# A hybrid attention, pooling and mixture-of-experts layer: the order of shared-expert requests and rows at the two ends of the tile loop, and softmax exponentials taken head by head from PSUM

## The chip, the core and the metric

The program runs on one core of one Trainium2 chip. The metric is the device time of one launch in microseconds (us), shown as the median of three runs. The profile is of one further execution; its page and its trace give times in us from the first instruction.

## What is computed

One layer over 2048 tokens of width 1024, then a final RMSNorm (cut from the reference; `mod` is a matrix product of the conditioning vector with a 1024 x 6144 matrix, split in six rows):

```python
h = modulate(rmsnorm(x, norm1_g), shift1, scale1)
q, k, v, u = split(h @ w_in)            # 512, 128, 128, 512 columns
a = sink_window_attention(rope(q), rope(k), v, sinks)   # 8 heads of 64, chunks of 64, window of 2 chunks
#   s = q k^T * 64**-0.5;  m = max(s.max(-1), sink);  p = exp(s - m)
#   a = (p / (p.sum(-1) + exp(sink - m))) @ v
p = multiscale_pool(u, pool_w, pool_scale)              # windows of 2, 4, 8, 16, one 128 x 128 matrix each
x = x + gate1 * (concat([a, p]) @ w_out)
h2 = modulate(rmsnorm(x, norm2_g), shift2, scale2)
x = x + gate2 * (routed_experts(h2) + shared_expert(h2))   # 128 experts of width 256, 8 per token
out = rmsnorm(x, final_g)
```

In the very first chunk of 64 queries the keys of the chunk before it don't exist and are masked.

## The kernel before

The program is written out by hand for five engines: TensorE (PE), VectorE (DVE), ScalarE (ACT), GpSimd (POOL) and SyncE (SP, which issues nearly all DMAs). Each engine runs its list in order, and semaphores are the only link between them. It has four stages.

**Start.** The matrix `ada_w` of the conditioning comes in 24 pieces of 1 MB, which PE multiplies in between the first tiles (`between_products`, L1229). The modulation rows that come out are spread over the partitions by PE (`spread`, L1239) and copied out by DVE (`modulation_rows`, L865).

**Tile loop.** There are 16 tiles of 128 tokens, and `tiles` calls every engine's `step(i)` for i from -2 to 17. Tiles 2 to 13 of it are a hardware loop, the rest is written out. Step i is a software pipeline: PE does the scores and output of tile i, the projections of tile i+1 and the router of tile i-1. Within a step PE goes through: transposes of the normed rows `xn` (L1364), scores into PSUM banks B[0] and B[1] (L1389), pool bands into B[7], ranks of tile i-2, the projections (L1421 to L1426), transposes of `h2` (L1364), transposes of the probabilities (L1443, they wait for `v_P`), the pool part of the output product (`out_pool`, L1338 to L1342, it waits for `a_mh` and `v_ml`), the router product (L1461), PV (L1470), transposes of q and k (L1482, L1483), and the rest of the output product (`out_attention`, L1350 to L1359, and `out_pool` once more).

The softmax of a tile goes: DVE scales the scores from PSUM into the tile `sc` in SBUF (L931, L932), takes the maximum (L935), joins it with the sink (L936), subtracts (L937, L938, then `v_sub`). ACT takes the exponentials of the sinks and of all of `sc` in one instruction (L652, L653, then `a_exp`). DVE sums (L975), adds the sink, inverts (L976, L977) and scales `sc` (L978, then `v_P`). On ACT the sum of squares of the next rows (L656), a logarithm and an exponential with a table load each (L659, L660), and the copies out of the projections follow: L663, L664, and L667 (`a_mh`).

DVE normalizes the next-but-one tile's rows `xn` (L1013, L1014) late in its step, and behind it makes the low part of the attention output (L1017, `v_al`).

Between the projections and `out_pool` of step 0 alone, `pool_weights` folds the pool matrices into `w_out`: PE makes eight products (L1330) in three banks in turn, ACT copies the high part (L679), DVE the low part (L995). DVE then folds the gate into the attention rows of `w_out` (L998 for rows 0 and 1, L1000 for rows 2 and 3, `v_fold`) and makes the low part of two (L1009, `v_wl`).

**Shared expert.** It works on the same 16 tiles: `shared(j)` on PE (L1260, L1284) takes `xTs[j % 4]`, which SP loads with `shared_rows(j)` (L448) from what the tile loop stored (L423). DVE writes the result to `yss[j % 2]` (L911, L912, `sh_ys`), and SP stores that (L485, `sh_st`); DVE's j-th waits for the store before the last. The first four turns lie inside steps 15 and 16 of the tile loop.

**Routed experts.** A loop over units of up to two half blocks of 64 rows (L1526, L1533), with the weights of 128 experts, 3 MB each, in a ring of four slots that SP refills (L429, L430, L435) when PE has released one. A last stage adds the two tables and norms.

## Time and profile before

| | us |
|---|---|
| median of 3 runs | 2808.79 (2799.83 to 2815.68) |
| the profiled execution's own time | 2805.8 |
| its span, first to last instruction | 2803.8 |
| PE busy in it | 2651.5 (95%) |
| DVE / ACT / POOL busy | 1439.0 / 840.5 / 806.3 |

The busy times are sums over stages with different limits. The stretch to 180 us is the start, to about 720 us the tile loop, to about 860 us the shared expert, to about 2720 us the routed experts, then the last stage. What an edit is worth is read from the waits of its own stretch.

### The profile page before, as it was taken

To read this page: it belongs to the slowest core of one execution; us is meant where nothing else is said; L and a number is where in the kernel's file an instruction comes from. 1 tells how busy PE (TensorE), PEld (TensorE's weight loads), DVE (VectorE), ACT (ScalarE), POOL (GpSimd) and SP (SyncE) were. 2 spreads that over 40 slices of the span, in tenths; PEclk is the share of its full clock that TensorE was granted. 3 is DMA by queue.
4 is the path that set the end of the run, shared out by engine and by line. 5 is a ranking of instruction groups with operands and counts; after the bars stand their busy time and mean duration, and the time that the engine had idled before them with its cause. 6 is when DMAs were issued, how large, how long until landed. Compare 5 with 4: busy or idle time off the path is not lost.

```text
span 2803.8 us, 46310 instructions
## 1 busy us (share of the span) xinstructions
PE 2651.5 (95%) x13342; PEld 1257.4 (45%) x13343; DVE 1439.0 (51%) x2391; ACT 840.5 (30%) x1304; POOL 806.3 (29%) x460
## 2 busy tenths in 40 slices
PE   4899999999999999999999999999999999999980
PEld 1578777776443333333333333333333333333330
DVE  4578888886433444444444444444444444444335
ACT  3344444443102222222222222222222222222224
POOL 0012222222211333333333233332333233333230
PEclk7999999999999999999999999999999999999995
DMA  8622212114537656879998987989889967879948
GB/s 335 241 76 75 71 64 75 68 68 143 210 110 264 211 172 209 298 249 338 349 343 292 338 299 255 340 287 346 288 296 306 330 200 253 281 239 336 354 107 359
DMA packets 140217, 664.09 MB, mean 237 GB/s; under 512 B 30275, under 2 KB 31172, under 8 KB 87574
## 3 DMA queue, kind: packets, MB, share of 16 engines
q1 hardware_dynamic: 89958, 528.96, 47.7%
q0 software_dynamic: 50224, 134.69, 21.8%
q8 instruction: 19, 0.31, 0.0%
q14 instruction: 16, 0.13, 0.0%
HBM read 569.55 MB, written 127.02 MB: 248 GB/s over the span
## 4 chain that ended last, share of the span: by engine, by line
PE 86%; DMA 6%; DVE 4%; issue 2%; ACT 1%; SPq 1%; another core or an unknown queue 0%; DVEq 0%; ACTq 0%; POOLq 0%
PE PB L1526 36%; PE PB L1533 19%; PE PB L1364 6%; PE PB L1260 4%; DMA arena<-in_w_up_e 3%; PE PB L1421 2%; PE PB L1422 2%; PE PB L1426 2%; PE PB L1284 2%; PE PB L1350 1%; PE PB L1539 1%; DMA arena<-in_ada_w 1%; PE PB L1461 1%; DMA arena<-acc_tab 1%; PE PB L1338 1%
## 5 line engine op out<-in xcount | busy, mean ns | idle before, releaser
L1526 PE MATMUL PB<-arena 128*64 x2528 | 1111.5, 592 | 1.1 <-DVE arena L1142 1.1
L1527 PE MATMUL PB<-arena 128*64 128x512 f32 x2528 | 1111.5, 592 | 0.0
L610 POOL DMA_INDIRECT acc_tab<-arena,rec x157 | 482.0, 3070 | 1160.6 <-DVE rec L1178 796.5
L1526 PEld LDWEIGHTS PB<-arena 128*64 128x64 f32 x2528 | 346.4, 137 | 723.1 <-issue 723.1
L1533 PE MATMUL PB<-arena 128*64 x1264 | 605.2, 601 | 2.7 <-ACT arena L755 2.7
L1534 PE MATMUL PB<-arena 128*64 128x512 f32 x1264 | 605.3, 601 | 0.0
L1139 DVE COPY arena<-arena 128x4096 f32 x160 | 367.6, 2297 | 133.0 <-DMA arena<-in_w_up_e 65.4
L1175 DVE SCALAR_TENSOR_TENSOR arena<-PB,RW,arena 128x512 f32<-128x512 f32 x314 | 221.3, 746 | 271.6 <-PE PB L1534 235.8
L1527 PEld LDWEIGHTS PB<-arena 128*64 128x64 f32 x2528 | 346.5, 137 | 0.0
L568 POOL DMA_INDIRECT rec_tab<-recs,posi x128 | 142.2, 1111 | 626.7 <-DVE recs L960 589.9
L1145 DVE TENSOR_TENSOR arena<-arena,PB 128x256 f32<-128x256 f32 x158 | 96.6, 611 | 400.8 <-ACT arena L746 362.9
L755 ACT COPY arena<-arena 128x2048 f32 x158 | 298.6, 1890 | 0.7 <-issue 0.7
L1533 PEld LDWEIGHTS PB<-arena 128*64 128x64 f32 x1264 | 160.7, 137 | 302.3 <-issue 302.3
L746 ACT ACTIVATE arena<-PB 128x256 f32<-128x256 f32 x158 | 60.7, 384 | 748.9 <-PE PB L1527 748.9
L1142 DVE COPY arena<-PB 128x512 f32<-128x512 f32 x159 | 110.0, 692 | 255.5 <-PE PB L1364 255.4
L1364 PEld LDWEIGHTS PB<-cst,arena 128*128 128x128 f32 x1528 | 166.1, 141 | 142.2 <-issue 136.0
L1364 PE MATMUL PB<-cst,arena 128*128 128x128 f32 x1528 | 207.9, 279 | 9.6 <-DVE arena L1014 8.9
L576 POOL DMA_INDIRECT arena<-h_tab,rec x161 | 170.7, 1060 | 127.4 <-issue 93.9
L749 ACT ACTIVATE arena<-PB 128x512 f32<-128x512 f32 x159 | 95.3, 599 | 369.5 <-PE PB L1364 369.5
L1534 PEld LDWEIGHTS PB<-arena 128*64 128x64 f32 x1264 | 160.8, 137 | 0.0
L752 ACT ACTIVATE arena<-PB 128x256 f32<-128x256 f32 x158 | 60.7, 384 | 245.7 <-PE PB L1534 245.7
L1421 PE MATMUL PB<-WI,XT 128*128 128x512 f32 (+1 forms) x384 | 133.1, 359 | 0.7 <-DVE arena L924 0.4
(277 smaller groups left out, 2627.4 us busy)
## 6 DMA issues: line engine op xcount, KB each, us to landing
arena<-in_w_gate_e SPq DMA_DIRECT2D x128, 1024.0 KB
arena<-in_w_up_e SPq DMA_DIRECT2D x128, 1024.0 KB
arena<-in_w_down_e SPq DMA_DIRECT2D x128, 1024.0 KB
arena<-in_ada_w SPq DMA_DIRECT2D x24, 1024.0 KB, 9.3
arena<-in_x SPq DMA_DIRECT2D x32, 512.0 KB, 3.4
acc_tab<-arena SPq DMA_DIRECT2D x32, 512.0 KB, 2.6
arena<-acc_tab SPq DMA_DIRECT2D x6, 2048.0 KB, 22.3
h_tab<-arena SPq DMA_DIRECT2D x16, 512.0 KB
```

Of the source, the lines that this page charges most:

```text
L568: g.indirect_dma_start(rec_tab, bass.IndirectOffsetOnAxis(ap=posi[:, j:j + 1], axis=0), recs[:, j, :].bitcast(i32), None).then_inc(s["st_r ...
L576: g.indirect_dma_start(xg[n % AHEAD], None, h2_tab, bass.IndirectOffsetOnAxis(ap=rec[:, n % UNROLL, 0:1], axis=0), bounds_check=T - 1, oob ...
L610: g.indirect_dma_start(acc_tab, bass.IndirectOffsetOnAxis(ap=rec[:, n, 1:2], axis=0), ys[n % 2], None, bounds_check=2 * T - 1, oob_is_err= ...
L755: nc.scalar.copy(WBD, RING[:, bass.ds(act.snap(at + GUW), HALF)]).then_inc(s["a_cd"], 1)
L1139: V.tensor_copy(WBGf[n % 2], RING[:, bass.ds(at, GUW)]).then_inc(s["v_cg"], 1)
L1175: last_ = V.scalar_tensor_tensor(out=ys[n % 2][:, c * 512:(c + 1) * 512], in0=B[4 + c], scalar=RW[:, bass.ds(b, 1)], in1=G2[:, c * 512:(c ...
L1364: last = tr(B[banks[k // 4]][:, (k % 4) * P:(k % 4 + 1) * P], src[:, k * P:(k + 1) * P], ident)
L1421: mm(B[4 + n][:, 0:w], xh[:, k, :], w_hi[:, k, cs], start=(k == 0), stop=False)
L1526: mm(B[7][0:SUB, :], xTm[:, k, 0:SUB], wa(k), start=(k == 0), stop=(k == KD - 1))
L1527: last = mm(B[7][SUB:P, :], xTm[:, k, SUB:P], WBG[n % 2][:, k], start=(k == 0), stop=(k == KD - 1))
L1533: mm(B[4 + c][0:SUB, :], hT[:, k, 0:SUB], wa(k), start=(k == 0), stop=(k == 1))
L1534: last = mm(B[4 + c][SUB:P, :], hT[:, k, SUB:P], WBD[:, k * D + c * 512:k * D + (c + 1) * 512], start=(k == 0), stop=(k == 1))
```

## The change

It has three groups of edits.

**Softmax.** DVE no longer copies the scores: it takes the maximum of B[0] and of B[1] in PSUM (four heads each), joins it with the sink and the scale in one small instruction, and makes the negative maximum `sneg`. ACT takes the exponentials in eight instructions, a head each, straight from PSUM with `scale` and with `sneg` as the bias, and each gives the sum of its head (`sden`) as accumulator output. DVE's subtraction and sum over `sc` go. The mask of the first chunk is written into PSUM. `pool_weights`, which reuses the banks, waits for `a_exp` in place of `v_sub`.

**The loop's beginning.** DVE's `next_rows(-1)` (the rows of tile 1) stands ahead of the rotation of q and k. `pool_weights` uses four banks in turn and ends at six low parts; the last two are waited for by the first `out_pool`. Folds 2 and 3 of `w_out` move behind the copy of the probabilities, and in step 0 `attention_low` stands ahead of `next_rows`.

**The loop's end.** SP loads the shared expert's rows 4 and 5 between steps 15 and 16, in place of behind step 16; the stores of results 0 and 1 lie inside step 16, each as soon as the tile loop's own store ahead of it has been issued; and the loads of expert 0 and 1 stand at j = 2, 4 and 5 in place of 1, 3 and 4.

```diff
 def pool_bank(j):
-    return B[(3, 1, 0)[j % 3]]
+    return B[(1, 0, 3, 7)[j % 4]]
...
# SP, step(i)
                     sp.dma_start(rows(acc_tab, i - 1), x1).then_inc(s["st_x1"], 16)
+                if isinstance(i, int) and i == NT:
+                    shared_store(0)
                 if ok(i - 1):
                     W8(sp, "v_h2", i)
                     sp.dma_start(rows(h2_tab, i - 1), h2).then_inc(s["st_h2"], 16)
+                if isinstance(i, int) and i == NT:
+                    shared_store(1)
...
+            def shared_store(j):
+                sp.wait_ge(s["sh_ys"], j + 1)
+                W8(sp, "sh_st", 16 * j)
+                sp.dma_start(acc_tab[T + j * P:T + (j + 1) * P, :], yss[j % 2]).then_inc(s["sh_st"], 16)
...
             def gate2():
+                for j in range(2):
+                    sp.wait_ge(s["sh_gu"], j + 1)
+                    shared_rows(j + 4)
...
# ACT, step(i)
                     A_(sexp, sexp, ACT.Exp)
-                    A_(sc, sc, ACT.Exp).then_inc(s["a_exp"], 1)
+                    for h in range(NH):
+                        last = A_(sc[:, h, :], B[h // 4][:, (h % 4) * P:(h % 4 + 1) * P], ACT.Exp, scale=HD ** -0.5, bias=sneg[:, h:h + 1], accum_out=sden[:, h:h + 1])
+                    last.then_inc(s["a_exp"], 1)
...
# DVE, step(i)
-                    V.tensor_scalar(sc[:, 0:4, :], B[0]..., HD ** -0.5, None, ALU.mult)
-                    link(V.tensor_scalar(sc[:, 4:8, :], B[1]..., HD ** -0.5, None, ALU.mult))
...
-                    link(V.tensor_reduce(smax, sc, AX.X, ALU.max))
-                    link(V.tensor_tensor(smax, smax, sinkb[:, :], ALU.max))
+                    V.tensor_reduce(smax[:, 0:4], B[0]..., AX.X, ALU.max)
+                    link(V.tensor_reduce(smax[:, 4:8], B[1]..., AX.X, ALU.max))
+                    link(V.scalar_tensor_tensor(out=smax, in0=smax, scalar=HD ** -0.5, in1=sinkb[:, :], op0=ALU.mult, op1=ALU.max))
                     V.tensor_tensor(sexp, sinkb[:, :], smax, ALU.subtract)
-                    V.tensor_tensor(sc, sc, smax.unsqueeze(2).to_broadcast([P, NH, P]), ALU.subtract).then_inc(s["v_sub"], 1)
+                    V.tensor_scalar(sneg, smax, -1.0, None, ALU.mult).then_inc(s["v_sub"], 1)
...
                     W8(v, "a_exp", i + 1)
-                    link(V.tensor_reduce(sden, sc, AX.X, ALU.add))
...
+                if isinstance(i, int) and i == -1:
+                    next_rows(i)
...
-                    for k in range(2, 4):
-                        V.tensor_tensor(w_out[:, k, :], w_out[:, k, :], G1, ALU.mult).then_inc(s["v_fold"], 1)
...
                     V.tensor_copy(PT[:, 4:8, :], B[1]...).then_inc(s["v_PT"], 1)
                 if isinstance(i, int) and i == 0:
+                    for k in range(2, 4):
+                        V.tensor_tensor(w_out[:, k, :], w_out[:, k, :], G1, ALU.mult).then_inc(s["v_fold"], 1)
...
# PE
             def pool_weights():
                 pe.wait_ge(s["a_pw"], 1)
-                pe.wait_ge(s["v_sub"], 1)
+                pe.wait_ge(s["a_exp"], 1)
...
-                    W8(pe, "v_po", j - 2)
+                    W8(pe, "v_po", j - 3)
...
-                pe.wait_ge(s["v_po"], 8)
+                pe.wait_ge(s["v_po"], 6)
```

What the edits make of the lists is seen best on two engines. On SP, from step 16 of the tile loop on (`g_tab` is the load of gate 2 behind step 15, `hT_tab` to `arena` are the shared expert's rows), before:

```order
L469 DMA arena<-g_tab 128x1024
L411 DMA acc_tab<-arena 128x1024
L414 DMA h_tab<-arena 128x1024
L423 DMA hT_tab<-arena 128x1024
L448 DMA arena<-hT_tab 128x1024
L485 DMA acc_tab<-arena 128x1024
L448 DMA arena<-hT_tab 128x1024
L429 DMA arena<-in_w_gate_e 128x2048
L430 DMA arena<-in_w_up_e 128x2048
L435 DMA arena<-in_w_down_e 128x2048
```

and the same place of the changed kernel:

```order
L452 DMA arena<-hT_tab 128x1024 x2
L481 DMA arena<-g_tab 128x1024
L411 DMA acc_tab<-arena 128x1024
L457 DMA acc_tab<-arena 128x1024
L416 DMA h_tab<-arena 128x1024
L457 DMA acc_tab<-arena 128x1024
L427 DMA hT_tab<-arena 128x1024
L452 DMA arena<-hT_tab 128x1024
L433 DMA arena<-in_w_gate_e 128x2048
L434 DMA arena<-in_w_up_e 128x2048
L439 DMA arena<-in_w_down_e 128x2048
```

The loads of rows 4 and 5 stood behind the last store of the transposed rows, and stand three and more requests ahead of it now; the two result stores (L485, now L457) moved ahead of it too.

On DVE, in step -1, from the low parts of tile 0 on (the rotation is L984 to L987, now L1008 to L1011; the rows of tile 1 are L1013 and L1014, now L934 and L935), before:

```order
L928 TENSOR_TENSOR XT<-PB,XT 128x512
L889 TENSOR_SCALAR smallc<-smallc 128x1
L984 TENSOR_TENSOR arena<-arena,trig 128x160
L985 TENSOR_TENSOR arena<-arena,trig 128x10x8
L986 TENSOR_TENSOR arena<-arena,trig 128x10x8
L987 TENSOR_TENSOR arena<-arena 128x10x16
L895 TENSOR_TENSOR smallc<-smallc 128x1
L896 TENSOR_TENSOR smallc<-smallc 128x1
L897 TENSOR_SCALAR smallc<-smallc 128x1
L898 TENSOR_TENSOR smallc<-smallc 128x1
L1013 SCALAR_TENSOR_TENSOR arena<-arena,smallc 128x1024
L1014 TENSOR_TENSOR arena<-arena 128x1024
```

and of the changed kernel:

```order
L951 TENSOR_TENSOR XT<-PB,XT 128x512
L901 TENSOR_SCALAR smallc<-smallc 128x1
L907 TENSOR_TENSOR smallc<-smallc 128x1
L908 TENSOR_TENSOR smallc<-smallc 128x1
L909 TENSOR_SCALAR smallc<-smallc 128x1
L910 TENSOR_TENSOR smallc<-smallc 128x1
L934 SCALAR_TENSOR_TENSOR arena<-arena,smallc 128x1024
L935 TENSOR_TENSOR arena<-arena 128x1024
L1008 TENSOR_TENSOR arena<-arena,trig 128x160
L1009 TENSOR_TENSOR arena<-arena,trig 128x10x8
L1010 TENSOR_TENSOR arena<-arena,trig 128x10x8
L1011 TENSOR_TENSOR arena<-arena 128x10x16
```

The four instructions of the rotation, which wait for the projections of tile 0, moved from ahead of the rows of tile 1 to behind them.

## Rows read from the trace of the kernel before

**Rows 1.** Busy time by stretch, us (instructions), then granted clock, DMA share, GB/s.

```profile
350.00:386.00 36.00, 35.64 (x220) 28.71 (x219) 31.10 (x76) 16.96 (x35) 8.42 (x9) 1.00 0.21 72
721.00:725.00 4.00, 4.00 (x6) 1.69 (x5) 1.29 (x2) 0.00 (x0) 0.00 (x0) 0.50 1.03 355
1200.00:2000.00 800.00, 799.27 (x3964) 303.32 (x3962) 346.33 (x410) 214.86 (x273) 277.66 (x138) 1.00 0.91 313
```

**Rows 2.** Waits of PE, 860 to 2720 us: total, times, longest.

```profile
PE PB L1539 <- DVE arena L1145: 7.8, 3, 6.5
```

**Rows 3.** Waits of PE, 147 to 640 us.

```profile
PE PB L1443 <- issue: 3.9, 12, 0.4
```

**Rows 4.** Timeline of one tile: start, duration, engine, line; in brackets its idle time.

```profile
379.36 0.20 ACT L659 ACTIVATE smallc<-smallc 128x1 f32<-128x1 f32 x1 [2.17 <-issue]
...
380.86 1.23 DVE L978 TENSOR_TENSOR arena<-arena,smallc 128x1024 f32<-128x1024 f32 x1
...
382.14 1.09 PE L1443 MATMUL PB<-cst,arena 128*128 128x128 f32 x8 [0.29 <-issue]
...
382.37 0.60 ACT L667 ACTIVATE XT<-PB 128x512 fp32r<-128x512 f32 x1
```

**Rows 5.** The same tile earlier: DVE and ACT around the softmax.

```profile
351.72 0.28 ACT L706 ACTIVATE arena<-PB 128x128 f32<-128x128 f32 x1 [1.85 <-PE PB L1461]
...
367.76 0.68 DVE L931 TENSOR_SCALAR arena<-PB 128x512 f32<-128x512 f32 x1
...
369.07 1.22 DVE L935 TENSOR_REDUCE smallc<-arena 128x8 f32<-128x1024 f32 x1
...
370.62 1.22 DVE L938 TENSOR_TENSOR arena<-arena,smallc 128x1024 f32<-128x1024 f32 x1
...
373.65 1.04 ACT L653 ACTIVATE arena<-arena 128x1024 f32<-128x1024 f32 x1
...
375.55 0.19 ACT L656 ACTIVATION_READ_ACCUMULATOR arena<-arena 128x1 f32 x1
```

**Rows 6.** Timeline of the start: ACT's end of the norm, DVE, PE.

```profile
68.11 0.20 ACT L660 ACTIVATE smallc<-smallc 128x1 f32<-128x1 f32 x1
...
85.77 1.09 PE L1364 MATMUL PB<-cst,arena 128*128 128x128 f32 x8 [2.69 <-DVE arena L1014]
```

**Rows 7.** Timeline, pool weights and folds in step 0.

```profile
116.32 7.49 PE L1330 MATMUL PB<-arena 128*128 128x512 f32 x16
...
124.47 0.69 DVE L995 TENSOR_TENSOR WLP<-PB,WHP 128x512 fp32r<-128x512 f32 x1 [0.17 <-ACT WHP L679]
125.08 2.35 DVE L998 TENSOR_TENSOR arena<-arena 128x1024 f32<-128x1024 f32 x2
126.07 0.48 PE L1338 MATMUL PB<-WHP,XT 128*128 128x512 f32 x1
...
130.22 2.35 DVE L1009 TENSOR_TENSOR WLA<-arena,WHA 128x1024 fp32r<-128x1024 f32 x2
...
136.19 0.72 PE L1359 MATMUL PB<-WHA,XT 128*128 128x512 f32 x2 [1.03 <-DVE XT L1017]
```

**Rows 8.** Chain that ended last, around 720 us: start, duration, what.

```profile
714.89 0.33 SPq L423
...
715.32 4.80 DMA arena<-hT_tab
...
720.17 6.76 PE PB L1260 x8
```

**Rows 9.** Timeline of PE before and behind that place.

```profile
712.71 1.04 PE L1364 MATMUL PB<-cst,arena 128*128 128x128 f32 x8
...
733.85 1.95 PE L1461 MATMUL PB<-arena 128*128 128x128 f32 x16
...
735.63 3.60 PE L1260 MATMUL PB<-arena 128*128 128x512 f32 x8
...
746.15 3.60 PE L1260 MATMUL PB<-arena 128*128 128x512 f32 x8
```

More of the change, by code:

```diff
@@ L34 @@
 ACT_PER_TILE = 7
-DVE_PER_TILE = 42
+DVE_PER_TILE = 40
 SUB = 64
@@ L219, in build @@
         wsum, winv = col(176), col(177)
-        posf = col(184, 8)
+        posf, sneg = col(184, 8), col(208, 8)
         gsel = small[:, 0:NG * TOPG].rearrange("p (a b) -> p a b", a=NG)
@@ L471, in _ @@
             tiles(sp, step, between={0: modulation_row, NT - 2: shared_weights, NT - 1: gate2})
-            for j in range(NT):
+            for j in range(2, NT):
                 if j + 4 < NT:
@@ L475, in _ @@
                     shared_rows(j + 4)
-                if j == 1:
+                if j == 2:
                     gate_up_after(0, 0)
                     down_after(0, 0)
-                if j == 3:
+                if j == 4:
                     gate_up_after(1, 1)
-                if j == 4:
+                if j == 5:
                     down_after(1, 1)
-                sp.wait_ge(s["sh_ys"], j + 1)
-                W8(sp, "sh_st", 16 * j)
-                sp.dma_start(acc_tab[T + j * P:T + (j + 1) * P, :], yss[j % 2]).then_inc(s["sh_st"], 16)
+                shared_store(j)
             sp.wait_ge(s["sh_y"], NT)
@@ L916, in shared, with next_rows, attention_low @@
                 shared_out(j - 1)
+            def next_rows(i):
+                if ok(i + 2):
+                    rstd_end(v1, y1, t1, r1, "v_v1", "a_y1", i + 3)
+                    W8(v, "p_xT", i + 2)
+                    link(V.scalar_tensor_tensor(out=xn, in0=xin, scalar=r1, in1=A1, op0=ALU.mult, op1=ALU.mult))
+                    V.tensor_tensor(xn, xn, B1, ALU.add).then_inc(s["v_xn"], 1)
+            def attention_low(i):
+                W8(v, "a_aT", i + 1)
+                V.tensor_tensor(xl[:, 0:2, :], B[0][:, 0:256].rearrange("p (a b) -> p a b", a=2), xhf[:, 0:2, :], ALU.subtract).then_inc(s["v_al"], 1)
             def step(i):
@@ L1009, in step @@
                         V.tensor_tensor(WLA[:, k, :], waf[:, k, :], WHA[:, k, :].bitcast(f32), ALU.subtract).then_inc(s["v_wl"], 1)
-                if ok(i + 2):
-                    rstd_end(v1, y1, t1, r1, "v_v1", "a_y1", i + 3)
-                    W8(v, "p_xT", i + 2)
-                    link(V.scalar_tensor_tensor(out=xn, in0=xin, scalar=r1, in1=A1, op0=ALU.mult, op1=ALU.mult))
-                    V.tensor_tensor(xn, xn, B1, ALU.add).then_inc(s["v_xn"], 1)
-                if ok(i):
-                    W8(v, "a_aT", i + 1)
-                    V.tensor_tensor(xl[:, 0:2, :], B[0][:, 0:256].rearrange("p (a b) -> p a b", a=2), xhf[:, 0:2, :], ALU.subtract).then_inc(s["v_al"], 1)
+                if isinstance(i, int) and i == 0:
+                    attention_low(i)
+                if not (isinstance(i, int) and i == -1):
+                    next_rows(i)
+                if ok(i) and not (isinstance(i, int) and i == 0):
+                    attention_low(i)
                 if last_tile:
@@ L1325, in pool_weights @@
                 pe.wait_ge(s["a_pw"], 1)
-                pe.wait_ge(s["v_sub"], 1)
+                pe.wait_ge(s["a_exp"], 1)
                 for j in range(8):
+                    if j == 3:
+                        pe.wait_ge(s["v_ml"], 1)
                     pe.wait_ge(s["v_sc"], j // 2 + 1)
-                    W8(pe, "v_po", j - 2)
+                    W8(pe, "v_po", j - 3)
                     mm(pool_bank(j), poolwT[:, j // 2, :], wpf[:, j // 2, (j % 2) * 512:(j % 2 + 1) * 512],
                        start=True, stop=True).then_inc(s["p_po"], 1)
-                pe.wait_ge(s["v_po"], 8)
+                pe.wait_ge(s["v_po"], 6)
             def out_pool(i, n):
@@ L1336, in out_pool @@
                 W8(pe, "a_mh", i + 1)
+                if isinstance(i, int) and i == 0:
+                    pe.wait_ge(s["v_po"], 8)
                 for k in range(4, KD):
```

7 lines of the change are left out of this document (4 added, 3 removed).

## The prediction

> **What bounds the kernel now.** I read first the busy time by stretch. PE is busy 35.64 of 36 us in a tile of the loop, with DVE at 31.10 and ACT at 16.96, and 799.27 of 800 us in the routed experts, where the DMA share is 0.91 [rows 1]. So PE sets the time nearly everywhere, and work taken from DVE or put on ACT is worth what PE waits for it, no more. Then the waits of PE, stretch by stretch. In the routed experts the largest sum is 7.8 us in three waits, so what PE gains ahead of them is carried to the end: each weight load there starts when PE has released a slot, and moves with it [rows 2]. In the tile loop one wait comes back: 12 times, 3.9 us in all, ahead of the transposes of the probabilities (L1443) [rows 3]. At the start and at the end of the tiles PE has waits of their own, which the timelines and the chain show [rows 6 to 9].
>
> **The loop's end.** Step 16 makes SP wait for the copy of the transposed rows. Its store is issued at 714.89, and only behind it, at 715.32, is the load of row 4 of the shared expert, which takes 4.80 us. PE starts `shared(4)` at 720.17, and its first eight passes take 6.76 us [rows 8]; in the stretch from 721 to 725 us the granted clock is 0.50, which is 1.2 GHz [rows 1], after PE had stood still for some 6 us. How much the place costs is read from both sides of it: the transposes end at 712.71 + 1.04 = 713.75, the router product starts at 733.85, so `shared(4)` has taken 20.1 us. A turn that waits for nothing takes 746.15 - 735.63 = 10.5 us [rows 9]. In the changed list rows 4 and 5 are asked for when PE has ended turns 0 and 1, behind step 15, over 25 us ahead of their use, and PE runs on at 2.4 GHz. **Gain 20.1 - 10.5 = 9.6 us**. What can take it back is DVE: the copy of result 2 waits for the store of result 0. That store moves ahead of the last h2 store as well, so it doesn't become the next thing late. Row 6 is asked for right behind the store at 714.89 and is used two turns (21 us) after `shared(4)` begins; the 3 MB of expert 0 stand behind it in the queue, not ahead. Row 7 stands behind these 3 MB, which take 8.9 us at the 355 GB/s of [rows 1], and has three turns, 31 us. What the two waits moved into step 16 hold back is SP's store of h2 (which itself waits for DVE's later work) and of the transposed rows; nobody on PE waits for either. The bounds are 6 us (no gain from the clock) and 10.5.
>
> **The loop's beginning, rows of tile 1.** ACT has the reciprocal root at 68.11 + 0.20 = 68.3 us. DVE makes `xn` of tile 1 only behind the rotation, which waits for the projections of tile 0, and PE waits 2.69 us for it until 85.77 [rows 6]. With `next_rows(-1)` ahead of the rotation, `xn` is there some 3 to 4 us behind (four small instructions and two of 1024 columns, like L935 [rows 5]), by 72 us. What is late next is the modulation sum, that DVE now reaches as soon as the rotation is done; it is needed one batch of transposes later. **Gain 2.6 us**, bounds 1 and 2.7. The pieces of `ada_w` behind this are asked for when PE releases buffers, so they move along.
>
> **Pool weights and folds.** The eight products keep PE busy for 7.49 us from 116.32, nearly one behind the other [rows 7], so a fourth bank gives some 0.5 us at most. What moves is the tail: the last low part ends at 124.47 + 0.69 = 125.16, PE starts its transposes behind it, and `out_pool` starts at 126.07 [rows 7]. With six low parts awaited, the transposes run while the last two are made, and `out_pool` starts near 124.7: 1.4 us earlier. DVE's list is then 2.35 us for two folds (L998), the copy of the probabilities, 2.35 for the other two, 2.35 for the low parts (L1009), then `attention_low`. Counted from 124.7, the low parts end at 124.7 + 2.35 + 0.7 + 2.35 + 2.35 = 132.45. Before they ended at 130.22 + 2.35 = 132.57, so they hardly come earlier; but L1359 no longer waits for the rows of tile 2 (1.03 us of wait in the row). Four products of some 0.4 us lie between, so it starts at 134.0 in place of 136.19. **Gain 2.1 us**, bounds 0 (if the load of `w_out`, which is asked for when PE has used a piece, lands late) and 3. `next_rows(0)` is then late by less than a microsecond, and PE has half of the output product of tile 0 to do before it wants its rows.
>
> **Softmax.** DVE drops the maximum over SBUF (L935, 1.22 us), the subtraction (L938, 1.22) and the sum (L975, of the size of L935); two reductions of 128x512 from PSUM take the place of two copies of that size (0.68 each, L931) [rows 5]. The trace has no reduction from PSUM: it lies between half of L935 (0.61) and a full L935; I take 0.68, since L935 goes at the same rate per element as the copy. With one small instruction more, `v_sub` comes 2.3 us earlier and `v_P` some 3.5 us earlier. At present L978 ends at 380.86 + 1.23 = 382.09 and PE starts L1443 at 382.14, after an idle time of 0.29 [rows 4]. That is the wait of the loop. **Gain 3.9 us** over its 12 times, if the next thing wanted, ACT's `a_mh`, isn't later.
>
> On ACT one exponential of 1.04 us becomes eight. A copy-like ACTIVATE of 128x128 from PSUM takes 0.28 us and a read of the accumulator 0.19 [rows 5]. A head so costs between 0.28 (the read hidden) and 0.67 (both, and an assumed gap of 0.1 behind each). I take 0.47, their plain sum: 3.8 us for eight, 2.7 more than before. The cover is this: ACT stands idle 2.17 us before L659, waiting for DVE [rows 4], and it starts 2.3 us earlier. That is 4.5 us, so up to (4.5 + 1.04) / 8 = 0.69 us a head nothing on PE is late. For the gain of 0.3 a tile, `a_mh` (L667, ending at 382.97 [rows 4]) has to come 0.2 us earlier, so up to 0.66 a head.
>
> The Trainium skill (ScalarE: Activation LUTs, section "What ACT_TABLE_LOAD costs") speaks against this edit: an ACTIVATE with a pointer bias costs about 280 ns plus 0.833 ns per element, 93 ns more than with immediates, and neighbours overlap by 93 ns. An estimate by that page is 0.39 - 0.09 + the accumulator's read, about 0.5 us a head. No row here has a pointer bias on ACT, so its 93 ns aren't shown by this trace; the sum of the whole change would be the same by either price.
>
> **Sum.** 9.6 + 2.6 + 2.1 + 3.9 = 18.2 us. Against the profiled execution (2805.8, of which 2803.8 are the span) that is 2787.6. The profiled one lies 3.0 under the median of the runs shown, 2808.8; the forecast for the median is 2808.8 - 18.2 = 2790.6.
>
> **Rivals.**
> 1. *Only the loop's end gives* (time 2808.8 - 9.6 = 2799, down to 2797). The start's gains meet a transfer: `w_out`'s rows or a piece of `ada_w`; and in the tile `a_mh` is late as soon as `v_P` isn't. For it: `a_mh` ends at 382.97, and L1443, behind which L1338 stands, ends at 382.14 + 1.09 = 383.23 [rows 4], so the next wait is close. Against it: ACT's own chain is waiting for DVE, which gets faster.
> 2. *The routed experts take it back* (2808.8 - 18.2 + 9.6 = 2800). With the DMA share at 0.91 [rows 1], the weights could be the true bound, and PE would find them as late as before. For it: three waits, one of 6.5 us. Against: 7.8 us of waits in 1860 us [rows 2], and loads that are released by PE.
> 3. *ScalarE becomes the bound of the tile* (slower). Eight instructions with PSUM source, bias, scale and accumulator cost more than any row shows. From 0.69 us a head on, PE waits 8 x the excess in each of some 14 tiles; the other gains (14.3 us) are used up at 0.69 + 1.02 / 8 = 0.82. At 0.95 a head the loss is 14 x 8 x 0.26 = 29 us, the time 2808.8 - 14.3 + 29 = 2824. Nothing in the profile has such a price.
>
> **How the numbers follow.** Forecast, all four gains in the main: 0.64. Rival 1: 0.18; rival 2: 0.12; rival 3: 0.06. About 0.5% (14 us) is what a measurement of this kernel can tell from no change. The forecast's own range, with the bounds of the terms that are likely together, is 2783 to 2797. To hold 8 in 10 I reach to rivals 1 and 2: 2782 to 2802. A forecast that falls a few us short ends within 0.5%, so faster gets 0.63, same 0.31, slower 0.06.
>
> **What would show it.** `shared(4)` of PE begins with no wait for a DMA and its eight passes take 3.4 us at clock 1.00; from one router product to the next turn nothing over 0.5 us. The wait at L1443 in the loop is gone, and a tile is shorter by 0.3 us. PE's transposes of tile 1 wait under 0.2 us. The eight exponentials take 3 to 5 us a tile. Wrong would be: a wait of PE at L1338 for ACT in every tile; a wait for `xTs` at turns 6 or 7; sums of waits over 15 us in the routed experts.

## The result, and the profile after

Seven runs of each kernel on the same chip give 2780.99 us for the changed kernel (2778.65 to 2789.68) and 2801.68 for the one before (2798.57 to 2815.68): ratio 0.9924, 95% interval 0.9909 to 0.9939, faster by more than 0.5%. The forecast time was 2790.6, its range 2782 to 2802, so the time lies 1 us below the range and 9.6 below the forecast. The forecast change, 18.2 us or 0.65%, lies inside the interval; the change measured in these runs is 20.7 us. So of the 9.6 us, 7.1 are the baseline (2808.79 in the forecast, 2801.68 here) and 2.5 the change. Over 32 runs of the later comparisons the kernel before has a median of 2804.39, so by that count the three runs that the forecast started from stood 4.4 us high. Three terms of the sum were also too small, that of the softmax most of all.

The windows of the changed kernel, in the columns of [rows 1] (a tile of the loop, the loop's end, the routed experts):

```profile
284.00:320.00 36.00, 35.93 (x225) 29.30 (x223) 28.16 (x75) 18.82 (x50) 8.75 (x8) 1.00 0.21 73
701.00:705.00 4.00, 4.00 (x12) 1.81 (x11) 0.00 (x0) 0.73 (x2) 2.63 (x3) 1.00 0.70 189
1200.00:2000.00 800.00, 799.33 (x3964) 303.39 (x3962) 345.91 (x409) 214.83 (x273) 267.05 (x138) 1.00 0.91 313
```

In 36 us of the loop DVE has 2.9 us less to do and ACT 1.9 more, and PE is busy 35.93 where it was 35.64. The clock at the loop's end is 1.00, 2.4 GHz, where [rows 1] has 0.50. The experts are as they were.

The softmax in one tile of the loop of the changed kernel, timeline, against [rows 4, 5]:

```profile
288.84 0.68 DVE L957 TENSOR_REDUCE smallc<-PB 128x4 f32<-128x512 f32 x1
...
289.43 0.68 DVE L958 TENSOR_REDUCE smallc<-PB 128x4 f32<-128x512 f32 x1
...
292.41 0.35 ACT L664 ACTIVATE arena<-PB,smallc 128x128 f32<-128x128 f32 x1
292.66 0.19 ACT L664 ACTIVATION_READ_ACCUMULATOR arena<-PB,smallc 128x1 f32 x1
292.75 0.35 ACT L664 ACTIVATE arena<-PB,smallc 128x128 f32<-128x128 f32 x1
...
295.15 1.09 ACT L668 ACTIVATE arena<-arena 128x1024 bf16<-128x1024 f32 x1
...
298.36 1.23 DVE L1000 TENSOR_TENSOR arena<-arena,smallc 128x1024 f32<-128x1024 f32 x1
...
300.93 1.12 PE L1452 MATMUL PB<-WI,XT 128*128 128x256 f32 x8
301.89 1.04 PE L1390 MATMUL PB<-cst,arena 128*128 128x128 f32 x8
302.09 0.60 ACT L675 ACTIVATE arena<-PB 128x512 f32<-128x512 f32 x1 [2.27 <-PE PB L1452]
...
302.76 1.04 PE L1469 MATMUL PB<-cst,arena 128*128 128x128 f32 x8
...
303.55 0.47 PE L1364 MATMUL PB<-WHP,XT 128*128 128x512 f32 x1
```

The reduction from PSUM costs 0.68 us. Eight heads start at 292.41 and the next instruction at 295.15, so a head costs 2.74 / 8 = 0.34 us. The read of the accumulator starts 0.25 us behind its exponential, and the next exponential 0.09 behind the read: each starts some 0.1 us ahead of the recorded end of the one before it. The read isn't hidden, it adds 0.09 us a head. DVE ends the scaled probabilities at 298.36 + 1.23 = 299.59, and PE starts on them at 302.76, so they are 3.2 us early; in [rows 4] PE stood waiting and started 0.05 us behind their end. The wait at these transposes (now L1469) is gone. ACT now waits for PE's projections, no longer for DVE.

At the loop's end, timeline of PE, against [rows 8, 9]:

```profile
699.19 1.04 PE L1390 MATMUL PB<-cst,arena 128*128 128x128 f32 x8
700.06 3.60 PE L1282 MATMUL PB<-arena 128*128 128x512 f32 x8
...
710.59 1.61 PE L1487 MATMUL PB<-arena 128*128 128x128 f32 x13
```

From the transposes' end, 700.23, to the router product it is 10.4 us in place of 20.1. The waits of PE in the experts of the changed kernel, against [rows 2], have the same place and a smaller largest one:

```profile
PE PB L1565 <- DVE arena L1167: 5.6, 4, 3.3
PE PB L1559 <- ACT arena L767: 2.7, 1, 2.7
```

**Where the time went, by PE's own marks.** Between the first router product and the 15th (r0 to r14), before 507.3 us, after 497.8; of the 9.5, 2.9 belong to a few tiles that were up to 0.6 us longer in the one profiled execution of before than in the others (the other profiled kernels with its softmax take 504.0 to 504.4), and 6.6 to the change: 36.08 us a tile became 35.57. From r14 to r15, 58.57 before, 48.83 after: 9.7. From PE's first transposes to r0, 110.79 before, 105.83 after: 5.0. The shared expert, the experts and the last stage differ by 1.6 in all, and the first transposes begin 0.9 later. Together 24.9 us, the difference of the two spans.

### The profile page after: what moved, and what is told of

Its sections match the earlier page's. It is cut to its first block, busy times and chain, and to the rows that moved or that the text cites. A ratio compares the mean times of both kernels' runs of the same rounds, so it can differ in the third digit from the quotient of the medians.

```text
span 2778.9 us, 46496 instructions
## 1 busy us (share of the span) xinstructions
PE 2645.8 (95%) x13342; PEld 1256.7 (45%) x13343; DVE 1382.3 (50%) x2360; ACT 869.7 (31%) x1544; POOL 789.4 (28%) x460
## 4 chain that ended last, share of the span: by engine, by line
PE 89%; DMA 7%; DVE 2%; issue 1%; SPq 1%; ACT 1%; DVEq 0%; POOLq 0%; ACTq 0%
PE PB L1552 36%; PE PB L1559 18%; PE PB L1390 6%; DMA arena<-in_w_up_e 4%; PE PB L1282 4%; PE PB L1447 3%; PE PB L1448 3%; PE PB L1452 3%; PE PB L1376 2%; PE PB L1306 2%; DMA arena<-in_ada_w 1%; PE PB L1565 1%; PE PB L1487 1%; PE PB L1364 1%; PE PB L1365 1%; PE PB L1368 1%
## 5 line engine op out<-in xcount | busy, mean ns | idle before, releaser
L620 POOL DMA_INDIRECT acc_tab<-arena,rec x157 | 462.6, 2946 | 1175.5 <-DVE rec L1200 734.0
## 6 DMA issues: line engine op xcount, KB each, us to landing
arena<-in_w_up_e SPq DMA_DIRECT2D x128, 1024.0 KB, 10.4
arena<-in_w_down_e SPq DMA_DIRECT2D x128, 1024.0 KB, 10.4
```

The lines of the kernel that those rows point to most:

```text
L620: g.indirect_dma_start(acc_tab, bass.IndirectOffsetOnAxis(ap=rec[:, n, 1:2], axis=0), ys[n % 2], None, bounds_check=2 * T - 1, oob_is_err= ...
```

## The experiments

Each number of a stretch below comes from the profiled execution of that kernel, by the same three marks. The parts alone come first.

**e1: the softmax part alone.** The kernel before, with the diff's part under ACT and DVE's lines of the scores, and nothing at the two ends:

```diff
-                    A_(sc, sc, ACT.Exp).then_inc(s["a_exp"], 1)
+                    for h in range(NH):
+                        last = A_(sc[:, h, :], B[h // 4]..., ACT.Exp, scale=HD ** -0.5, bias=sneg[:, h:h + 1], accum_out=sden[:, h:h + 1])
+                    last.then_inc(s["a_exp"], 1)
...
```

> The kernel before with the softmax edits alone (the maximum in PSUM, eight exponentials from PSUM with accumulator sums, no subtraction and no sum on DVE, pool_weights waiting for a_exp). Theory A (a wait of PE costs more than the idle time that the trace shows, since the transposes before and behind it stop overlapping): the wait at the transposes of the probabilities goes, and each tile of the loop is shorter by 0.60 to 0.70 us, 8 to 10 us over the loop. Rival B (my forecast's price): only the idle time goes, 0.3 us a tile, 4 us. Rival C (the gain per tile of the whole change comes from other edits): no shorter tile here.

Measured: 2801.11 us against 2804.39, ratio 0.9988 (0.9973 to 1.0003); a tile 35.57 us, r0 to r14 497.7, so 6.3 to 6.7 us against the kernels with the old softmax. The ratio alone (3.4 us, from 8 less to 1 more) can't tell this from the 3.9 of the forecast or from nothing; the stretch can.

**e2: the loop's end alone.** All edits on SP:

```diff
 def gate2():
+    for j in range(2):
+        sp.wait_ge(s["sh_gu"], j + 1)
+        shared_rows(j + 4)
...
+                if isinstance(i, int) and i == NT:
+                    shared_store(0)
...
```

> The kernel before with the edits of SP alone: rows 4 and 5 of the shared expert asked for behind step 15, the stores of results 0 and 1 inside step 16, the loads of expert 0 and 1 at j = 2, 4 and 5. Theory: shared(4) on PE begins with no wait for a DMA, and from the last transposes of h2 to the last router product it takes 10.5 us in place of 20.1, so 9.6 us less, all of it carried to the end. Rival (the routed experts' weight stream takes it back): the shared expert ends 9.6 us earlier, but the sum of PE's waits in the routed experts grows by as much, and the time is unchanged.

Measured: 2796.11 us, ratio 0.9956 (0.9940 to 0.9973); r14 to r15 48.83 us, 9.7 less; a tile as before.

**e3: the loop's beginning alone.** `next_rows(-1)` early, four banks, folds 2 and 3 later, `attention_low` ahead:

```diff
-            return B[(3, 1, 0)[j % 3]]
+            return B[(1, 0, 3, 7)[j % 4]]
...
+                if isinstance(i, int) and i == -1:
+                    next_rows(i)
...
```

> The kernel before with the edits of the loop's beginning alone: next_rows(-1) early, four banks and six low parts, folds 2 and 3 behind the copy of the probabilities, attention_low ahead of the rows in step 0. Theory: the first router product comes 4 to 5 us earlier, counted from the first transposes, 2.6 us of it by the rows of tile 1 and 2.1 by the folds; a tile of the loop is as long as before. Rival (a load of w_out or of a piece of ada_w is met instead): 2 us or less.

Measured: 2799.31 us, ratio 0.9978 (0.9965 to 0.9991); first transposes to r0 105.82 us. The three parts' ratios are 0.0012, 0.0044 and 0.0022 under one, 0.0078 together, and the whole is 0.0076 under it. Each of these has an interval of about 0.0015 to both sides, so they would hide a few microseconds; the stretches don't. The changed kernel has each of the three as the part alone has it, to 0.1 us: 497.8 and 497.7, 48.83 and 48.83, 105.83 and 105.82. The parts add, and none takes another's place.

**e4: of the softmax, the sum alone.** DVE scales, takes the maximum and subtracts as before; ACT takes the exponentials head by head from SBUF with the sums as accumulator outputs:

```diff
-                    A_(sc, sc, ACT.Exp).then_inc(s["a_exp"], 1)
+                    for h in range(NH):
+                        last = A_(sc[:, h, :], sc[:, h, :], ACT.Exp, accum_out=sden[:, h:h + 1])
+                    last.then_inc(s["a_exp"], 1)
...
-                    link(V.tensor_reduce(sden, sc, AX.X, ALU.add))
```

> The kernel before in which only DVE's sum over the exponentials goes: eight exponentials from SBUF, a head each, with accumulator sums and no bias operand; the copies from PSUM, the maximum and the subtraction stay as they were. The probabilities are ready 1.2 us earlier, but DVE reaches the next rows' mean square no earlier, so ACT's a_mh comes no earlier. Theory A (a_mh has room behind the transposes): each tile is shorter by 0.4 to 0.7 us. Rival D (a_mh is wanted at once, so the other half of DVE's saving is needed too): the wait at the transposes goes and a wait for ACT at the first product of out_pool takes its place, 0.0 to 0.3 us a tile gained.

Measured: 2799.0 us, ratio 0.9980 (0.9965 to 0.9995); a tile 35.57 us, r0 to r14 497.7. The one reduction of 1.22 us taken off DVE gives the whole 6.6; the work on PSUM and the subtraction on ACT add nothing, since PE already waited for nothing. A head is cheaper from SBUF and without a pointer bias (timeline):

```profile
299.75 0.29 ACT L654 ACTIVATE arena<-arena 128x128 f32<-128x128 f32 x1
299.95 0.19 ACT L654 ACTIVATION_READ_ACCUMULATOR arena<-arena 128x1 f32 x1
300.04 0.29 ACT L654 ACTIVATE arena<-arena 128x128 f32<-128x128 f32 x1
```

They start 0.29 us apart, against 0.34 in the changed kernel: 0.20 to the read and 0.09 behind it, against 0.25 and 0.09. The Trainium skill (ScalarE: Activation LUTs, "What ACT_TABLE_LOAD costs"), which the prediction quoted, gives an ACTIVATE with a pointer bias about 280 ns plus 0.833 ns an element, 93 ns less with immediates, and neighbours an overlap of 93 ns. An estimate by it for 128 elements is 387 ns and 294. The rows agree, with 0.35 to 0.40 us in the changed kernel and 0.29 here, and so does the overlap, 0.09 to 0.10. What both prices of the prediction for a head, 0.47 and about 0.5, left out is that the read overlaps too, on both of its sides: 0.35 + 0.19 - 0.10 - 0.10 = 0.34.

**e5: of the loop's end, only the rows.** `gate2` asks for rows 4 and 5, and the stores stay behind step 16:

```diff
 def gate2():
+    for j in range(2):
+        sp.wait_ge(s["sh_gu"], j + 1)
+        shared_rows(j + 4)
...
-                if j + 4 < NT:
+                if 2 <= j and j + 4 < NT:
```

> The kernel before with one part of SP's edits: rows 4 and 5 of the shared expert are asked for behind step 15. The stores of results 0 and 1 stay behind step 16. Theory: shared(4) begins with no wait, but DVE's copy of result 2 still waits for the store of result 0, and PE's down product of turn 3 waits for that copy: of the 9.6 us of the place 5 to 8 are gained, and a wait of 1.5 to 4 us for DVE stands inside shared(4). Rival: the stores have nothing to do with it, 9.6 us gained.

Measured: 2794.3 us, ratio 0.9974 (0.9964 to 0.9984); r14 to r15 48.83 us, the whole gain. DVE does wait 8.7 us for the store, but PE isn't late for it (timelines of DVE and of PE):

```profile
718.16 0.69 DVE L914 TENSOR_TENSOR arena<-PB,arena 128x512 f32<-128x512 f32 x1 [8.68 <-DMA acc_tab<-arena]
718.77 0.68 DVE L915 TENSOR_TENSOR arena<-PB,arena 128x512 f32<-128x512 f32 x1
```

```profile
719.66 3.60 PE L1287 MATMUL PB<-arena 128*128 128x512 f32 x8
723.09 1.95 PE L1464 MATMUL PB<-arena 128*128 128x128 f32 x16
```

DVE's copy of result 2 ends at 719.45, and PE's next product that needs the banks begins at 719.66 with no idle time: a cover of 0.2 us. I had expected this kernel to lose 5 to 8 of the 9.6 us. That was wrong, and the rival right.

**e6: of the loop's end, only the stores.**

```diff
+                if isinstance(i, int) and i == NT:
+                    shared_store(0)
...
+                if isinstance(i, int) and i == NT:
+                    shared_store(1)
```

> The kernel before with the other part of SP's edits: the stores of results 0 and 1 lie inside step 16, rows 4 and 5 are still asked for behind step 16. Theory: PE waits for row 4 as before, 6.4 us, at the lower clock for its first passes behind it; nothing is gained (0 to 1 us, since fewer transfers stand beside row 4). Rival: the stores were what held row 4 up, and half of the 9.6 us or more is gained.

Measured: 2806.82 us, ratio 1.0010 (0.9993 to 1.0027); r14 to r15 58.2 us, nothing gained. PE waits as before (waits, 700 to 740 us):

```profile
PE PB L1268 <- DMA arena<-hT_tab: 6.7, 1, 6.7
```

**e7: twice the exponentials.** The changed kernel with eight spare exponentials, the same in all but the output, ahead of the real ones:

```diff
                     for h in range(NH):
+                        spare = A_(sq[:, h * P:(h + 1) * P], B[h // 4]..., ACT.Exp, scale=HD ** -0.5, bias=sneg[:, h:h + 1], accum_out=col(216 + h))
+                    ch.link(spare)
+                    for h in range(NH):
```

> The changed kernel with each head's exponential computed once more into a spare tile, ahead of the real one: 8 x 0.34 = 2.8 us and a link more of ACT in each tile. ACT stands idle 2.27 us before L675 and 0.31 before L671 in the changed kernel. Theory: the chain of ACT (square, logarithm, exponential, each with a table load, then the copies) comes 2.9 us later less this cover, so a_mh is late by some 0.8 to 1.1 us a tile and PE waits for ACT at the first product of out_pool; 10 to 14 us slower than the changed kernel. Rival (the cover is what the forecast had, over 4 us in all): nothing.

Measured: 2780.65 us, ratio to before 0.9924 (0.9907 to 0.9940), that of the changed kernel; a tile 35.74 us, 0.17 more, where I had expected 0.8 to 1.1. PE has no recorded wait in its loop. The timelines of ACT and PE show the cover used up:

```profile
299.61 1.12 PE L1455 MATMUL PB<-WI,XT 128*128 128x256 f32 x8
...
300.93 0.20 ACT L675 ACTIVATE smallc<-smallc 128x1 f32<-128x1 f32 x1
301.04 0.58 ACT L678 ACTIVATE arena<-PB 128x512 f32<-128x512 f32 x1
301.44 1.04 PE L1472 MATMUL PB<-cst,arena 128*128 128x128 f32 x8
301.52 0.27 ACT L679 ACTIVATE arena<-PB 128x128 f32<-128x128 f32 x1
301.68 0.60 ACT L682 ACTIVATE XT<-PB 128x512 fp32r<-128x512 f32 x1
...
302.42 0.47 PE L1367 MATMUL PB<-WHP,XT 128*128 128x512 f32 x1
```

The copies follow with no idle time. They start 1.43 us behind the start of PE's last projections, where it is 1.16 in the changed kernel (302.09 - 300.93), so ACT is 0.27 us later. The last copy ends at 302.28, and PE's product that needs it starts at 302.42, 0.98 us behind the start of the transposes, where the changed kernel has 0.79 (303.55 - 302.76). The 0.19 more is the longer tile: PE is late for ACT there, though the profile records no wait. Sixteen exponentials are a price of 0.69 us for each of the eight: it is where the prediction put the end of the cover. My expectation had the right place and four times the size or more; of the 2.7 us put on ACT its own idle time took up all but 0.27.

**e8 and e11: how early the probabilities come.** The changed kernel with four, and with two, spare reductions of 1.22 us on DVE between the wait for ACT and the inverse:

```diff
                     W8(v, "a_exp", i + 1)
+                    for h in range(4):
+                        V.tensor_reduce(col(216 + 8 * h, 8), sc, AX.X, ALU.add)
```

The expectation of e11 names a place behind the multiplication; its edit has the two where e8 has the four.

> The changed kernel with four reductions over the exponentials, whose results nobody reads, ahead of the sum with the sink: v_P comes 4.9 us later in each tile. In the changed kernel v_P is ready at 299.59 and PE wants it at 302.76 in the tile read. Theory: 3.1 us are cover; PE waits 1.7 to 1.8 us a tile by the trace, and the tile is longer by 2.1 to 2.4 us (the lost overlap of the transposes too), 28 to 33 us over 14 tiles. Rival (a wait costs only its idle time): 1.8 us a tile, 25 us.

> The changed kernel with two spare reductions of 128x1024 (SBUF, 1.2 us each) on DVE between the multiplication by the reciprocal sum and the next wait for ScalarE, as in the run with four of them that made a tile 1.58 us longer. Theory (the probabilities come 3.1 us ahead of their use at PE in the changed kernel): 2.4 us fit into the cover, a tile stays at 35.57 to 35.65 us, PE's idle time over 11 tiles stays under 1.5 us, the time is that of the changed kernel within 2 us. Rival (DVE has no such slack, and any time put on it in a tile is late for PE somewhere): 0.6 us or more a tile, 10 us or more in all.

With four: 2801.2 us, ratio to before 0.9988 (0.9970 to 1.0006), a tile 37.15 us. With two: 2783.77 us, ratio 0.9922 (0.9905 to 0.9940), a tile 35.57 us. With four, the transposes of the probabilities wait in each tile (timelines of DVE and PE, and waits of PE):

```profile
300.82 4.58 DVE L999 TENSOR_REDUCE smallc<-arena 128x8 f32<-128x1024 f32 x4
305.33 0.15 DVE L1000 TENSOR_TENSOR smallc<-smallc 128x8 f32<-128x8 f32 x1
```

```profile
303.74 1.12 PE L1454 MATMUL PB<-WI,XT 128*128 128x256 f32 x8
304.70 1.04 PE L1392 MATMUL PB<-cst,arena 128*128 128x128 f32 x8
307.09 1.09 PE L1471 MATMUL PB<-cst,arena 128*128 128x128 f32 x8 [1.36 <-DVE arena L1002]
307.94 0.47 PE L1366 MATMUL PB<-WHP,XT 128*128 128x512 f32 x1
```

```profile
PE PB L1471 <- DVE arena L1002: 15.8, 12, 1.4
```

The four take 305.33 - 300.82 = 4.5 us and not four times 1.22, since they start 1.13 apart. Less the 3.2 us of cover read in the changed kernel that is 1.3 us, and the wait is 1.36; two of them, some 2.3 us, fit.

Here is the reason for the larger softmax term. The recorded idle time is 1.36 us, and the tile is 37.15 - 35.57 = 1.58 longer: the wait costs 0.22 more than its record. In the kernel before it was 0.29 recorded and 36.08 - 35.57 = 0.51 paid, again 0.22 more. Unhindered, the second batch of transposes starts 302.76 - 301.89 = 0.87 us behind the first, 0.17 ahead of the first one's recorded end; behind a wait it starts after that end. The other 0.05 lie behind it: the next product starts 307.94 - 307.09 = 0.85 us later, in place of 303.55 - 302.76 = 0.79. Record and cost differ by the overlap that is lost. I had expected 2.1 to 2.4 us from e8, having counted the four reductions as 4.9 us.

**e9: of the beginning, only the rows of tile 1. e10: only the pool weights and folds.**

```diff
# e9, on DVE
+                if isinstance(i, int) and i == -1:
+                    next_rows(i)
...
# e10, on PE
-                    W8(pe, "v_po", j - 2)
+                    W8(pe, "v_po", j - 3)
...
-                pe.wait_ge(s["v_po"], 8)
+                pe.wait_ge(s["v_po"], 6)
...
```

> The kernel before with one part of the change: DVE makes the normed rows of tile 1 ahead of the rotation of tile 0. Theory (the start has two parts that add, and a stand of PE costs its idle time and, in some executions, slow clock behind it): the wait of 2.7 us at L1365's first transposes of tile 1 is gone, from the first transposes to the first router product it takes 108.1 us (110.8 before, 105.8 with both parts, 113.3 in the executions where the clock falls to 0.50 behind that wait), and no stretch at 84 to 90 us has a clock of 0.50. The time is 2.6 us below before, ratio 0.9990. Rival (the modulation sum, which DVE now reaches later, is needed soon enough to bring a wait back): 109.5 us or more, and a wait of PE over 1 us at some product between 85 and 100 us.

> The kernel before with one part of the change: the pool weights in four banks, six low parts awaited ahead of the transposes in place of eight, the last two folds behind the copy of the probabilities, and the low part of the attention of tile 0 ahead of the rows of tile 2. Theory (prediction's step, 2.1 us): from the first transposes to the first router product it takes 108.4 to 108.7 us where the clock stays up, 111 where it falls to 0.50 behind the wait of 2.7 us at 85 us, which stays. Rival (the parts of the start are not independent; one of them carries it all): 110.8 or 105.8 us. The time is 2.1 us below before, ratio 0.9992.

Measured: e9 2798.8 us, ratio 0.9986 (0.9974 to 0.9998), first transposes to r0 108.8 us; e10 2800.94 us, ratio 0.9989 (0.9976 to 1.0001), 110.5 us. Neither number is what one part off 110.8 would leave; the expectation of e10 had allowed for 111. The stretch cut in pieces says why (each piece but the wait from start to start):

| kernel | first projections | wait for `xn` of tile 1 | transposes, spread behind it | pool products to next rows |
|---|---|---|---|---|
| before, e4, e6 | 3.8 to 4.0 | 2.69 | 0.93, 4.62 | 28.93 to 28.96 |
| e1, e2, e5 | 4.8 to 4.9 | 2.69, 2.70 | 1.76, 5.34 to 5.43 | 28.93 to 28.96 |
| e10 | 4.9 | 2.69 | 1.76, 5.44 | 26.02 |
| e9 | 4.8 | 0 | 0.87, 4.62 | 28.98 |
| after | 4.9 | 0 | 0.87, 4.62 | 25.98 |

The pool part is worth 28.96 - 25.98 = 3.0 us (forecast 2.1). The rows of tile 1 take away 2.69 us of wait and 0.17 of lost overlap, 2.9 (forecast 2.6). And there are two courses of the clock, in executions of kernels whose lists are the same up to there. In one, PE is at 2.4 GHz in nearly all of the first projections and behind the wait of 2.69. In the other it is at 1.2 GHz for the first 2.2 to 2.5 us of the projections and again behind the wait, which costs 0.9 and 1.6 us (timeline and windows of PE in e10; granted clock, DMA share, GB/s):

```profile
86.42 1.97 PE L1373 MATMUL PB<-cst,arena 128*128 128x128 f32 x8 [2.69 <-DVE arena L1020]
88.18 4.61 PE L1244 MATMUL PB<-arena,cst 128*128 128x512 f32 x8
```

```profile
84.00:88.00 4.00, 1.58 (x8) 0.80 1.02 418
88.00:92.00 4.00, 4.00 (x9) 0.77 0.98 409
```

The same window, 84 to 88 us, of the kernel before:

```profile
84.00:88.00 4.00, 2.23 (x12) 1.00 1.01 410
```

Each of e3, e7, e8, e9, e11 and the changed kernel, which don't have that wait, has the longer first projections (4.8 to 5.1 us) and no stretch at 1.2 GHz later in the start. So the beginning gives 5.0 us against the first course (110.8 to 105.8) and 7.5 against the second (113.3 to 105.8). Three of seven profiled executions with the wait had the first course, and four the second. e9 is 4.5 under its likes (113.3), e10 2.8 under its own. So e9's rival, that the modulation sum brings a wait back, didn't come.

Where the pool part gains more than forecast is seen in the changed kernel (timeline of PE), against [rows 7]:

```profile
115.26 7.13 PE L1354 MATMUL PB<-arena 128*128 128x512 f32 x16
...
131.31 0.47 PE L1381 MATMUL PB<-WHA,XT 128*128 128x512 f32 x1 [0.32 <-DVE WLA L1033]
...
132.30 0.62 PE L1385 MATMUL PB<-WHA,XT 128*128 128x512 f32 x2
```

From the first pool product to the last attention products of this half (L1359, now L1385) it was 136.19 - 116.32 = 19.9 us, the forecast had 134.0 - 116.32 = 17.7, and it is 132.30 - 115.26 = 17.0. The four products ahead of them take 132.30 - 131.31 = 1.0 us, where the forecast had four times 0.4.

**e12: one step more.** In the changed kernel PE's first transposes still wait 6.2 us for DVE, and behind the copies of the modulation rows stand the root's small operations and a wait for ACT (timeline of DVE, changed kernel):

```profile
52.03 0.69 DVE L877 COPY arena<-PB 128x512 f32<-128x512 f32 x1 [0.17 <-PE PB L1261]
52.76 0.15 DVE L901 TENSOR_SCALAR smallc<-smallc 128x1 f32<-128x1 f32 x1
54.69 0.16 DVE L907 TENSOR_TENSOR smallc<-smallc 128x1 f32<-128x1 f32 x1 [1.78 <-ACT smallc L672]
...
55.46 1.28 DVE L934 SCALAR_TENSOR_TENSOR arena<-arena,smallc 128x1024 f32<-128x1024 f32 x1
```

Tile 0's root needs no modulation row, so it can stand ahead of them:

```diff
+            rstd_begin(ssq1, v1, ("a_sq1", "v_v1"), 1)
+            rstd_end(v1, y1, t1, r1, "v_v1", "a_y1", 1)
             modulation_sum(0, B[0], slice(64, 128))
             modulation_rows(0, (B[1], B[2], B[3], B[4]), (B1, A1))
...
-                    rstd_end(v1, y1, t1, r1, "v_v1", "a_y1", i + 3)
+                    if not (isinstance(i, int) and i == -2):
+                        rstd_end(v1, y1, t1, r1, "v_v1", "a_y1", i + 3)
+                    else:
+                        v.wait_ge(s["v_bc"], 4)
...
-                if ok(i + 2):
+                if ok(i + 2) and not (isinstance(i, int) and i == -2):
```

> The changed kernel with one step more: DVE makes the reciprocal root of tile 0 ahead of the first modulation sum in place of behind its rows, so that only the two operations over 1024 columns stand between the modulation rows and the first transposes. Theory (PE waits 6.2 us for DVE ahead of its first transposes, and the small operations of the root, with ScalarE's square root between them, are some 2.7 us of it): the first transposes start 2.5 to 2.8 us earlier against the products ahead of them, all behind moves along, and the time is 2778.3 where the changed kernel has 2781.0, ratio to before 0.9914 to 0.9917. Rival (the modulation rows' own wait, for the transfer that brings them or for PE's products, ends later than the root): nothing, 2781 and 0.9924.

Measured: 2775.9 us (2774.58 to 2781.16, 4 runs), ratio to before 0.9906 (0.9886 to 0.9925). Its median is 5.1 us below that of the changed kernel, but the intervals of the two ratios overlap, so the median alone doesn't settle the order. The profiled execution does show the mechanism (timeline of PE in this kernel):

```profile
54.87 1.07 PE L1395 MATMUL PB<-cst,arena 128*128 128x128 f32 x8 [3.46 <-DVE arena L940]
55.77 0.60 PE L1407 MATMUL PB<-cst,arena 128*128 128x128 f32 x4
57.67 0.47 PE L1452 MATMUL PB<-WI,XT 128*128 128x512 f32 x1 [1.30 <-DVE WI L883]
```

The wait is 3.46 in place of 6.16. Next late are the low parts of `w_in` (1.30 in place of a wait of 0.32). That takes 1 us back, but PE is at clock 1.00 here where it was at 0.67, and the first transposes and projections are 0.9 and 1.1 us shorter (windows, 54 to 62 us; this kernel first, then the changed one):

```profile
54.00:62.00 8.00, 5.83 (x31) 1.00 0.93 378
```

```profile
54.00:62.00 8.00, 3.52 (x14) 0.67 0.98 386
```

So 2.7 us of wait plus 105.83 - 104.41 = 1.4 us behind it. The second number I had not expected, and it rests on one profiled execution of each kernel.

## Why the prediction fell short, and what it had right

**The baseline.** The forecast counted from the median of three runs, 2808.79, and said that the profiled execution lay 3.0 us lower. Seven runs beside the changed kernel put it at 2801.7, 32 later runs at 2804.4. This is the largest part of the 9.6 us by either: from the 32 runs the same sum gives 2786.2, inside the range. That the time left the range took both, the high baseline and the terms that were too small; the first is chance, the second is not.

**The loop's end, 9.6 us: right.** It measured 9.7: r14 to r15 is 48.83 us in every kernel with the rows early (e2, e5, after), against 58.57 before, and against 57.1 to 58.5 in the others with them late. The fall of the clock to 0.50 is gone with the wait. The step's side remark, that the stores have to move too since DVE could take the gain back, described a real wait of DVE that misses PE by 0.2 us; e5 shows that the rows alone do it.

**Softmax, 3.9 us: mis-sized, it measured 6.6. This is the step that failed.** The place and mechanism were right: the wait at L1443 is gone, and `a_mh` isn't the next thing late. The step "that is the wait of the loop", 12 times the recorded 0.3, took the record as the cost. A wait of PE between two batches costs the record plus 0.22 us (before 0.29 and 0.51, e8 1.36 and 1.58). Tile by tile, e3 less e1 is 0.50 to 0.68 us in 11 tiles, and 0.34 and 0.38 in the first and last of the stretch. The price of a head, forecast as the plain sum 0.47, is 0.34, since rows that follow each other overlap by 0.1; on PE little hangs on that, for even 0.69 costs no more than 0.17 us a tile, as e7 shows. e4 shows that DVE's sum alone was enough.

**Pool weights and folds, 2.1: it measured 3.0.** Three waits of 1.41, 1.34 and 1.03 us, at the first transposes of the probabilities, at PV and at L1359 (the last one in [rows 7]), gave way to three others of 0.63, 0.45 and 0.32, which is 2.4 less; the eight pool products take 0.36 less from start to end. The step that was mis-sized is "Four products of some 0.4 us": they start 0.25 us apart, as recorded durations of neighbours overlap, and take 1.0 us in place of 1.6. It is the softmax's mistake the other way round: there too little was counted for a wait, here too much for work.

**Rows of tile 1, 2.6: it measured 2.9, and 1.6 more in executions where the clock falls behind the wait.** The profiled execution was one in which it didn't, so no row of before could show it. Another 0.9 us belongs to the first projections: in the three executions where these are short, the clock is back at 2.4 GHz no later than 0.4 us behind their start, in the four others 2.2 to 2.5 us behind. What sets that moment, and why it goes with the fall of the clock 24 us later, wasn't tried and stays open.

**Rivals.** Rival 1 (only the end gives) fell with the stretches of e1, e3 and e4. Rival 2 (the experts take it back) fell: from PE's first product there to its last they take 1863.8 us after, 1865.3 before. Their one long wait varies from 3.3 to 10.1 us between the 14 profiled executions, without regard to the edits; what sets it wasn't tried and stays open. Rival 3's threshold holds as far as e7 reaches: 0.69 us a head costs 0.17 us a tile.

**The sum as measured**: 9.7 + 6.6 + 5.0 or 7.5 = 21.3 or 23.8 us, against 20.7 between the medians of seven runs and 0.0076 x 2804 = 21.3 by the ratio (17.1 to 25.5 by its interval). The runs can't tell which of the two holds in the mean.

## What to carry to other kernels

On PE, where it sets the time, a wait in the record was a lower bound of its cost: around it the overlap of neighbours was lost, and sometimes the clock behind it. In a loop of short recorded waits, count record plus overlap, each tile. For work without waits, count from start to start, since recorded durations of neighbours overlap and their plain sum is too much (0.47 for 0.34 on ACT, 1.6 for 1.0 on PE, 4.9 for 4.5 on DVE). Before a change is costed in its full form, ask which single instruction pays for the wait: here one reduction off DVE gave all that the new softmax gave, and two early loads all that the reordered queue gave. A sum of microseconds is to be set against a baseline of more than three runs, or given as a ratio.

## What the runs showed of the hardware

- The start-to-start distance of ACTIVATEs of 128x128 with an accumulator output is 0.34 us from PSUM with a pointer bias and 0.29 from SBUF with none. The accumulator's read of 0.19 to 0.23 takes 0.09 of it: the next ACTIVATE starts 0.09 behind the read.
- A reduction of 128x512 from PSUM takes 0.68 us on DVE, as the copy of the same size.
- Behind the same recorded wait of 2.69 us the same products ran at 2.4 GHz in three executions and at 1.2 GHz in four (0.93 against 1.76 us for the eight transposes, from their start to the next product's). Behind a wait of 3.46 us in place of 6.16, one execution each, the window from 54 to 62 us has clock 1.00 in place of 0.67.
- A wait of PE between two batches of transposes cost 0.22 us more than its record: 0.29 recorded and 0.51 paid, 1.36 recorded and 1.58 paid.
